# Layer 1's queries computed channel by token, rotated with turned tables and a transfer between partitions

### What does this kernel compute?

```python
def rope(x, pos):
    ...
    cos, sin = jnp.cos(ang), jnp.sin(ang)
    x1, x2 = xf[..., :half], xf[..., half:]
    return jnp.concatenate([x1 * cos - x2 * sin, x2 * cos + x1 * sin], axis=-1)

def dsa_branch(h, pos, w_in, w_out):
    q, k, v, qi, ki, wi, z = jnp.split(h @ w_in, DSA_SPLITS, axis=-1)
    q = rope(q.reshape(B, S, DSA_HEADS, DSA_HEAD_DIM), pos)
    k = rope(k.reshape(B, S, DSA_KV_HEADS, DSA_HEAD_DIM), pos)
    ...
    o = dsa_attention(q, k, v, qi, ki, wi, top_k).reshape(B, S, DSA_WIDTH)
    return (o * jax.nn.silu(z)) @ w_out
```

### What was edited?

The projection now has the weights as the stationary operand and the activations as the moving one, so that a job gives 128 channels (one head) by 512 tokens; its 24 matmuls stay. The tables are turned once, after the indexer (8 transposes on PE, 6 copies on ScalarE, 4 transfers). A job is multiplied by both tables on VectorE; the product with the sine is sent by two transfers to the other half of the partitions, and one job later an addition (`q_add`) joins them before the store. A head's queries come from DRAM as 128 rows of 1,024 tokens, and ScalarE and VectorE split them straight from SBUF (`q_split`), with one instruction each and no transposes.

```diff
 
@@ -787,6 +787,8 @@
         idx_scores(t, range(4, IDX_HEADS))
         add("idx_mask", None, t=t)
     read_by["G"] = ("sc", now["sc"])
+    idx_read = ("b_full", now["b_full"])
+    add("tab_turn", {"b_full": 2, "tt": 2, "tab_ld": 4}, ring="B", jobs=2, freed=["tt"], scaled=now["scaled"], sc=now["sc"])
 
     bits = [31 - i for i in range(32)]
 
...
@@ -816,23 +818,37 @@
         search_end(st)
         if t == 5:
             search()
+    q_pending = []
+
+    def q_job(i, job):
+
+        slot = job % 2
+        proj(1, i, job, ["qp"], {"qp": 1, "q_swap%d" % slot: 2}, slot=slot, half=job // 4, m=job % 4,
+             st_before=now["st%d" % slot], added=now["rot"])
+        q_pending.append(dict(slot=slot, head=4 * (i - 3) + job % 4, half=job // 4, qp=now["qp"], swapped=now["q_swap%d" % slot]))
+
+    def q_add():
+        kw = q_pending.pop(0)
+        add("q_add", {"rot": 1, "st%d" % kw["slot"]: 1}, **kw)
+
     for i in (3, 4):
         for t in range(T):
             ahead(next_chunk(1, i), t)
             slot = t % 2
             st = search_begin()
-            rope_job(1, i, t, slot, extra_inc={"st%d" % slot: 1}, base=(i - 3) * CW, st_before=now["st%d" % slot])
+            q_job(i, t)
+            if len(q_pending) > 1:
+                q_add()
             search_end(st)
-    q_stored = (now["st0"], now["st1"])
 
     def t2_load(what, i, reader):
-        return add("t2_load", {"t2_ld": 1}, what=what, i=i, reader=reader, stored=q_stored).after["t2_ld"]
+        return add("t2_load", {"t2_ld": 1}, what=what, i=i, reader=reader, stored=first_q["stored"]).after["t2_ld"]
 
     def q_prep(h, ld):
-        s = None
-        for j in range(2):
-            s = split4("t2", 0, ("t2_ld", ld), dest="qT", slot2=h % 2, j=j)
-        return s.after["lo"], ("b_full", s.after["b_full"])
+        s = add("q_split", {"hi": 1, "lo": 1}, slot=h % 2, ld=ld, free=q_read[h - 2] if h > 1 else idx_read)
...
@@ -846,6 +862,11 @@
         return ("lo", s.after["lo"])
 
     def z_extra(k):
+        if k == 0:
+            q_add()
+            first_q["stored"] = (now["st0"], now["st1"])
+            first_q["ld"] = t2_load("q", 0, t2_free)
+            first_q["k0"] = add("k0_load", {"k0_ld": 1}, stored=first_q["stored"]).after["k0_ld"]
         if k in TWO_ROUNDS:
             search()
         if not bits and 8 <= k < 14 and after_bits:
@@ -854,11 +875,11 @@
...
-            first_q["ready"], rd = q_prep(0, ld)
+            first_q["ready"], rd = q_prep(0, first_q["ld"])
             first_q["v_ld"] = t2_load("v", 0, rd)
         if k == 12:
             for j in range(2):
...
         if k in (9, 11, 13):
@@ -870,8 +891,7 @@
             kind, incs, kw = after_bits.pop(0)
             add(kind, incs, **kw)
             p0_stored.extend(gate_free[j] for j in range(2))
...
@@ -911,6 +931,7 @@
                 ps = att["n"] % 3
                 args = s_step(1, h, qb, max(q_at[h], k_ready[h // GROUP]), z_done=p0_stored if h == 0 and i == 2 else None,
                               mask=mask_made[qb])
+                q_read[h] = ("a_full", now["a_full"])
                 if i == 3 and pv:
                     outputs()
...
@@ -1110,6 +1131,21 @@
 
         def v1_all(part, g):
             return act[part][:, 6 * S:8 * S].rearrange("p (a b) -> p a b", b=S)[:, :, g * CW:(g + 1) * CW]
+
+        cosT, sinT = xr[:, 36 * P:44 * P], xr[:, 44 * P:52 * P]
+        turned_tab = xr[:, 52 * P:60 * P]
+
+        def tiles_of(table, odd):
+
+            return table.rearrange("p (t c) -> p t c", c=P)[:, odd::2, :]
+
+        def q_side(slot):
+
+            return turned_tab[:, slot * CW:(slot + 1) * CW]
+
+        def q_swapped(slot):
+
+            return p0[:, slot * CW:(slot + 1) * CW]
 
...
@@ -1295,14 +1331,29 @@
                     half = n["job"] // 4
                     sp.dma_start(z_dram[n["lay"]][f:f + P, half * CW:(half + 1) * CW],
                                  gate_rows(s)).then_inc(sem["z_st%d" % n["slot"]], 16)
-                elif k == "proj" and n["name"] in ("q", "kv"):
+                elif k == "proj" and n["name"] == "kv":
                     sp.wait_ge(sem["rot"], s.after["rot"])
-                    if n["name"] == "kv":
-                        sp.wait_ge(sem["vcopy"], s.after["vcopy"])
+                    sp.wait_ge(sem["vcopy"], s.after["vcopy"])
                     t = n["job"]
-                    dst = (kv_dram[t * P:(t + 1) * P, :] if n["name"] == "kv"
-                           else q_dram[t * P:(t + 1) * P, n["base"]:n["base"] + CW])
-                    sp.dma_start(dst, p1[:, n["slot"] * CW:(n["slot"] + 1) * CW]).then_inc(sem["st%d" % n["slot"]], 16)
+                    sp.dma_start(kv_dram[t * P:(t + 1) * P, :], p1[:, n["slot"] * CW:(n["slot"] + 1) * CW]
+                                 ).then_inc(sem["st%d" % n["slot"]], 16)
+                elif k == "proj" and n["name"] == "q":
+                    sp.wait_ge(sem["qp"], s.after["qp"])
+                    sp.wait_ge(sem["rot"], n["added"])
+                    for a, b in ((0, HALF), (HALF, 0)):
+                        sp.dma_start(q_swapped(n["slot"])[a:a + HALF], q_side(n["slot"])[b:b + HALF]
+                                     ).then_inc(sem["q_swap%d" % n["slot"]], 16)
+                elif k == "q_add":
+                    sp.wait_ge(sem["rot"], s.after["rot"])
+                    sp.dma_start(q_dram[n["head"] * P:(n["head"] + 1) * P, n["half"] * CW:(n["half"] + 1) * CW],
+                                 p1[:, n["slot"] * CW:(n["slot"] + 1) * CW]).then_inc(sem["st%d" % n["slot"]], 16)
+                elif k == "tab_turn":
...
@@ -1339,8 +1390,10 @@
                     sp.wait_ge(sem["st0"], n["stored"][0])
                     sp.wait_ge(sem["st1"], n["stored"][1])
                     i = n["i"]
-                    src = {"q": q_dram[:, i * P:(i + 1) * P] if n["what"] == "q" else None,
-                           "k": kv_dram[:, (i % 2) * P:(i % 2) * P + P],
+                    if n["what"] == "q":
+                        sp.dma_start(t2[:], q_dram[i * P:(i + 1) * P, :]).then_inc(sem["t2_ld"], 16)
+                        continue
+                    src = {"k": kv_dram[:, (i % 2) * P:(i % 2) * P + P],
                            "v": kv_dram[:, 256 + (i % 2) * P:256 + (i % 2) * P + P]}[n["what"]]
                     sp.dma_start(t2[:].rearrange("p (t c) -> p t c", c=P),
                                  src.rearrange("(t p) c -> p t c", p=P)).then_inc(sem["t2_ld"], 16)
...
@@ -1651,6 +1706,22 @@
                     act_e.wait_ge(sem["og"], s.after["og"])
                     act_e.wait_ge(sem["b_full"], n["act_free"])
                     nc.scalar.activation(in4(act_at(0, d, half * CW, CW)), og_at(d, half), ACT.Copy).then_inc(sem["hi"], 1)
+                elif k == "tab_turn":
+                    act_e.wait_ge(sem["sc"], n["sc"])
+                    for j, into in enumerate((cosT, sinT)):
+                        act_e.wait_ge(sem["b_full"], s.before["b_full"] + j + 1)
+                        for odd in range(2):
+                            r = odd * HALF
+                            src = in4(bank(s.banks[j]))[r:r + HALF]
+                            if j:
+                                nc.scalar.activation(tiles_of(turned_tab, odd)[r:r + HALF], src, ACT.Copy, scale=2.0 * odd - 1.0)
+                            last = nc.scalar.activation(tiles_of(into, odd)[r:r + HALF], src, ACT.Copy,
+                                                        scale=-1.0 if j and odd else 1.0)
+                        last.then_inc(sem["tt"], 1)
+                elif k == "q_split":
+                    act_e.wait_ge(sem["t2_ld"], n["ld"])
+                    act_e.wait_ge(sem[n["free"][0]], n["free"][1])
+                    nc.scalar.activation(qT1(0, n["slot"], 0, S), t2[:], ACT.Copy).then_inc(sem["hi"], 1)
                 elif k == "v_split":
                     act_e.wait_ge(sem["t2_ld"], n["ld"])
...
@@ -1818,7 +1890,16 @@
                         dve.wait_ge(sem["rb"], 2)
                         nc.vector.tensor_tensor(key_rows(slot), bank(b), rs_row(n["half"]),
                                                 ALU.mult).then_inc(sem["fk"], 1)
-                    elif name in ("qi", "kv", "q"):
+                    elif name == "q":
+                        slot, c = n["slot"], n["half"] * CW
+                        dve.wait_ge(sem["a_full"], s.after["a_full"])
+                        dve.wait_ge(sem["tt"], 2)
+                        dve.wait_ge(sem["tab_ld"], 64)
+                        if n["st_before"]:
+                            dve.wait_ge(sem["st%d" % slot], n["st_before"])
+                        nc.vector.tensor_tensor(p1[:, slot * CW:(slot + 1) * CW], bank(b), cosT[:, c:c + CW], ALU.mult)
+                        nc.vector.tensor_tensor(q_side(slot), bank(b), sinT[:, c:c + CW], ALU.mult).then_inc(sem["qp"], 1)
...
@@ -2037,6 +2117,15 @@
                 elif k == "og_split":
```

(52 more changed lines are left out.)

7 lines of the change are left out of this document (5 added, 2 removed).

### What did one profiled run look like?

The page is one execution under the profiler, slowest core; times in us unless marked ns, Lnnn a source line. Parts: engine busy times, 40 slices in busy tenths (PEclk is TensorE's granted clock), DMA queues, the critical chain, the costliest instruction groups (busy, mean ns, idle before and its releaser), DMA issues.

```text
span 1291.5 us, 19427 instructions
## 1 busy us (share of the span) xinstructions
PE 1269.8 (98%) x6746; PEld 1089.2 (84%) x6746; DVE 814.7 (63%) x1587; ACT 594.9 (46%) x1173; POOL 509.6 (39%) x690
## 2 busy tenths in 40 slices
PE   9999999999999999999999999999899999999997
PEld 8888889999998888888888887887789998888885
DVE  7444545555556736546888789989878776344233
ACT  8422145454454214213355566684666664134222
POOL 1631044554546633333410523232566657432200
PEclk9999999999999999999999999999999999999999
DMA  6232432121112432322321323243222212431123
GB/s 211 76 114 82 123 114 67 49 74 50 57 33 66 131 98 82 98 72 80 110 67 42 98 85 104 89 128 99 92 82 83 74 43 73 139 106 41 50 65 90
DMA packets 94640, 111.16 MB, mean 86 GB/s; under 512 B 10193, under 2 KB 56529, under 8 KB 94545
## 3 DMA queue, kind: packets, MB, share of 16 engines
q1 hardware_dynamic: 94544, 109.92, 27.6%
HBM read 78.96 MB, written 27.79 MB: 83 GB/s over the span
## 4 chain that ended last, share of the span: by engine, by line
PE 79%; DVE 13%; ACT 5%; issue 2%; POOL 0%; DVEq 0%; POOLq 0%; ACTq 0%
PE psum L2050 22%; PE psum L2051 22%; PE psum L2052 22%; PE psum L2288 5%; ACT psum L1560 4%; DVE gz L1945 3%; PE psum L2272 3%; DVE act_lo L1673 2%; PE psum L2256 2%; DVE p L1681 1%; DVE psum L1682 1%; PE psum L2114 1%; DVE bits_u L1961 1%; DVE cs L2000 1%; DVE bits_u L1953 1%
## 5 line engine op out<-in xcount | busy, mean ns | idle before, releaser
L2050 PE MATMUL psum<-act_hi,ring_lo 128*128 128x512 f32 x640 | 251.6, 393 | 2.6 <-POOL ring_lo L1401 1.6
L2052 PE MATMUL psum<-act_hi,ring_hi 128*128 128x512 f32 x640 | 249.3, 390 | 0.0
L2051 PE MATMUL psum<-act_lo,ring_hi 128*128 128x512 f32 x640 | 249.2, 389 | 0.0
L1398 POOL CAST ring_hi<-raw 128x512 fp32r<-128x512 f32 x120 | 81.6, 680 | 347.6 <-DMA raw<-in_dsa_w_in 176.5
L2050 PE MATMUL psum<-ring_hi,act_lo 128*128 128x512 f32 x432 | 170.0, 394 | 2.2 <-POOL ring_lo L1401 2.2
L2051 PE MATMUL psum<-ring_lo,act_hi 128*128 128x512 f32 x432 | 169.0, 391 | 0.0
L2052 PE MATMUL psum<-ring_hi,act_hi 128*128 128x512 f32 x432 | 168.9, 391 | 0.0
L1401 POOL TENSOR_TENSOR ring_lo<-raw,ring_hi 128x512 fp32r<-128x512 f32 x120 | 161.8, 1348 | 9.7
L1673 DVE TENSOR_TENSOR act_lo<-psum,act_hi 128x512 fp32r<-128x512 f32 (+2 forms) x228 | 124.9, 574 | 57.6 <-ACT act_hi L1463 31.2
L2050 PEld LDWEIGHTS psum<-act_hi,ring_lo 128*128 128x128 f32 x640 | 120.2, 188 | 28.5 <-POOL ring_lo L1401 2.1
L2052 PEld LDWEIGHTS psum<-act_hi,ring_hi 128*128 128x128 f32 x640 | 120.2, 188 | 25.5
(11 more groups left out here) (313 smaller groups left out, 2554.4 us busy)
## 6 DMA issues: line engine op xcount, KB each, us to landing
raw<-in_dsa_w_in SPq DMA_DIRECT2D x48, 256.0 KB, 3.1
gz<-z_scratch SPq DMA_DIRECT2D x16, 512.0 KB, 3.4
raw<-in_ple_w_gate SPq DMA_DIRECT2D x32, 256.0 KB, 3.1
raw<-in_mla_w_in SPq DMA_DIRECT2D x19, 256.0 KB, 3.0
xr<-in_x_t SPq DMA_DIRECT2D x16, 256.0 KB, 6.1
z_scratch<-gz SPq DMA_DIRECT2D x16, 256.0 KB, 2.1
raw<-in_mla_w_out SPq DMA_DIRECT2D x16, 256.0 KB, 3.0
p<-in_x_t SPq DMA_DIRECT2D x16, 256.0 KB, 3.0
```

What stands on the lines that cost most here:

```text
L1398: last = nc.gpsimd.tensor_copy(dst, src[:, c0:c0 + cols])
L2050: nc.tensor.matmul(dst, lhs(1), rhs(0), start=start, stop=False)
L2051: nc.tensor.matmul(dst, lhs(0), rhs(1), start=False, stop=False)
L2052: return nc.tensor.matmul(dst, lhs(0), rhs(0), start=False, stop=stop)
```

### How long did it take before?

| | before |
|---|---|
| time, median of 3 runs (lowest to highest) | 1292.39 us (1291.6 to 1292.79) |
| the profiled execution: its own time, its span | 1293.26 us, 1291.5 us |
| PE, DVE, ACT, POOL busy | 98%, 63%, 46%, 39% of the span |
| granted TensorE clock, mean | 0.998 |
| 760 to 840 us (queries' projection and search): PE, DVE busy | 77.8, 76.3 of 80 us |
| 840 to 920 us (gate path and search): PE, DVE busy | 76.6, 71.0 of 80 us |
| 920 to 1080 us (attention of layer 1): PE, DVE busy | 155.2, 120.9 of 160 us |

### What was expected?

TensorE, busy for 98% of the span, was taken as the bound. 5.5 us less from transposes and perhaps 0.5 us from VectorE's rotation made about 6 us, so 1286.3 us, with a range of 1281.5 to 1291.5 us.

### Did it help?

The kernel now needs 1.2% more time.

The changed kernel takes 1307.77 us (median of 4 runs, 1306.59 to 1311.69) against 1292.31 us: 1.0125 times the time of before, 95% interval 1.0103 to 1.0148 (ratios here are taken over all executions, so they differ a little from the quotient of two medians). It is 15.5 us slower. The profiled execution is the slowest of the four: it took 1311.69 us, its span is 1309.9 us against 1291.5 us, so the profile has 18.4 us to account for.

What follows compares the result with a forecast made beforehand.

Steps and rivals of the forecast that it cites:

- TensorE work that goes away comes off the time: Attention: eight heads' query transposes go, 6.3 us; turning the tables puts 0.8 us back; 5.5 us less on the path.
- The two splits of a head move the same elements as before: Attention: splitting each head's queries into high and low parts moves the same elements as before; no change in time counted.
- Two multiplications and an addition cost VectorE at most 2.07 us a job, less than before: Queries' projection: rotation cost 2.22 us before; VectorE regains 0 to 0.2 us per job, TensorE sees perhaps 0.5 us.
- The other side that was named: Queries' projection: jobs chained through swap and store; VectorE loses about 0.8 us per job, kernel about 1296 us; slower: chance 0.13.
- The swaps run off the path: Queries' projection: the transfers swapping partition halves, 4 MB, run off the path.

### Why was the prediction wrong?

The forecast was 1286.3 us, 6 us faster; the kernel became 15.5 us slower. There are two main causes, as measured. Beside the queries' projection VectorE and GpSimd block each other: with GpSimd merely held back until VectorE was done, the changed kernel took 1301.2 us instead of 1307.8 us, 6.6 us less. And in the attention the split of the queries into high and low parts lengthens a softmax chain that already set the pace: one head of the attention took 19.58 us against 18.58 us, and 18.52 us with the split cut to 16 columns. With GpSimd held back, the first six heads still took 122.2 us instead of 115.2 us, which is most of the other 8.9 us.

- **TensorE work that goes away comes off the time.** This step failed. The prediction took TensorE's 155.2 busy us of 160 for a bound and subtracted 0.79 us of transposes per head. TensorE's busy time did fall, from 18.55 to 17.89 us per head, but it then stood idle for 1.7 us. With the transposes gone and the split cut to 16 columns a head took 18.52 us, only 0.06 us less than the 18.58 us before; with GpSimd's split of the output weights cut as well, 18.32 us. The transposes stood between two blocks where the way through ScalarE (high part, exponentials) and GpSimd (reciprocal, normalisation) takes 3.5 us by itself; without them TensorE waits there. A TensorE without gaps shows that its work covers the chain, not by how much.
- **The two splits of a head move the same elements as before.** This step failed too. The prediction put their cost at no change. The elements are the same, the cost is not. Before, the split came in two halves with one operand in PSUM, ScalarE and VectorE overlapping; after, it is one instruction of 1,024 columns on each, one after the other, with both operands of VectorE's in SBUF. GpSimd's normalisation stood still meanwhile (1.52 us instead of 0.48 us). With the split cut to 16 columns a head lost 1.06 us of its 19.58 us: that is what the split costs where it stands. In four pieces at four blocks, with the same elements and operands, a head took 18.79 us, and the normalisation 0.48 us. With the blocking taken away by a copy to PSUM (in two halves, and 1.05 us more of ScalarE's work), a head still took 19.59 us. So the place of the split decides; how much of its cost is the blocking of GpSimd and how much the longer work of ScalarE and VectorE is not shown.
- **Two multiplications and an addition cost VectorE at most 2.07 us a job, less than before.** The three instructions take 0.69, 0.68 and 0.68 us when nothing is in the way, so the size was right. What was missing is that the addition and the search's small comparison behind it read two operands from SBUF and wait for GpSimd's work on the weights: they took 0.93 us and 0.65 us on average from 755 to 900 us in the profiled execution, the slowest, against 0.68 and 0.16 us beside the projection with GpSimd held back. The jobs then took 5.82 us instead of 5.31 us, weights came late, TensorE stood for 4.9 us, and the clock was at its lower level, 0.50, after that. The Trainium skill ("SBUF — State Buffer", "Who interferes with whom") has the rule by which two SBUF inputs on VectorE contend with GpSimd's reads, and the runs here agree with it: a comparison that met GpSimd's subtraction took 1.22 us.
- **The other side that was named,** a chain through the swap and the store that would end the kernel at 1296 us, was near but not the cause. In the profile of the changed kernel VectorE waits neither for a swap nor for a store. With GpSimd held back VectorE waited 6.4 us in all for the store; with the weights' load put ahead of the store 23.8 us, and that kernel took 1319.4 us. The slower outcome that was named came, larger, and by another way.
- **The swaps run off the path:** this held. VectorE's idle time before the additions, which need the swapped halves, is 0.0 us.

What stays open: how the 1 us of the split divides between the blocking and the longer instructions; why the loss beside the projection varies so much (in seven profiles with the same projection the attention began between 927.80 and 937.52 us, and 927.46 us before, so the 6.6 us are a difference of medians and no constant); and what the first two heads lose, 4.0 us in the profile of the changed kernel and still 2.0 us with the split of the later heads cut to 16 columns.

### What carries over to other kernels?

Before counting removed work as gain, ask what stands in its place: look for the chain that ends at the next instruction of the busy engine, and if it ends within a few tenths of a microsecond of the work's own end (here 3.50 us without the transposes, 3.83 us with them), the work is only a filler. An operand that moved from PSUM to SBUF made VectorE's instructions meet GpSimd's here. Look at what GpSimd does at that moment, and either keep one operand in PSUM (1299.1 us instead of 1307.8 us here, though that edit also gave the store more time) or hold GpSimd back to a stretch where VectorE reads one (1301.2 us). In the kernel before, the same hold alone gave 0.1%.

### What did the hardware show?

- A VectorE instruction on 6 elements a partition took 1.22 us instead of 0.16 us when it met a GpSimd instruction of 1.58 us. The profile counts that as VectorE's busy time, not as a wait: the sign is a group whose mean (0.65 us) is several times its shortest (0.15 us).
- This blocking has a phase. GpSimd starts when a load of weights lands, and the load is issued behind the store of VectorE's result, so GpSimd can meet VectorE at the same point of each job: jobs of about 5.2 us or about 5.9 us follow each other in series. Seven profiles with the same projection had 5.25 to 5.82 us per job.
- After 4.9 us of idle TensorE the granted clock was 0.50, and 6 matmuls ran in 2 us where 11 do at 1.00. A gap of a few microseconds costs more than itself.
